# A new opening order with eight early weight slots and a new timetable of the mixed stretches in a two-layer PEER trunk

## What was changed

It gives the opening's dense work, on TensorE, ScalarE and VectorE, another order, with `chunk_order` to match. Eight halves (ZU, ZV, GA0, GA1 of block 1) instead of four go early into slots 1 to 8 of `uv_ring`, each after a chunk of its own, and the gathers into these slots each wait for the use of one half. Early halves no longer take a number in the weight ring. The transposes ahead of the two branch products become functions of their own. In the mixed stretches nearly every place in the three programs moves to another pick number, routes 2 and 3 take two picks between their parts instead of one, and the accumulator is added into `h` ahead of pick 127 of its own step instead of after pick 2 of the next. ScalarE's list changes in the same way as TensorE's; only its opening is shown.

```diff
 ON_DVE_FROM = PICKS - SHARE
-ACC_AT = 3
...
     query = [W_QRY0 + c for c in range(4)]
-    order = [(0, c) for c in dense] + [(1, Q), (1, KV), (0, W_GMLP), (0, W_ATTN), (1, ZU), (0, W_OUT0), (0, W_OUT1),
-                                       (1, ZV)] + [(0, c) for c in query]
-    order += [(1, c) for c in [GA0, GA1, GB0, GB1] + tail + query]
+    order = [(0, c) for c in dense + [W_GMLP, W_ATTN]] + [(1, KV), (0, W_OUT0), (0, W_OUT1), (1, Q), (0, W_QRY0)]
+    order += [(1, ZU), (1, ZV), (0, W_QRY0 + 1), (1, GA0), (1, GA1), (0, W_QRY0 + 2), (0, W_QRY0 + 3), (1, GB0), (1, GB1)]
+    order += [(1, c) for c in tail + query]
     order += [(2, c) for c in dense + tail + query]
     order += [(3, c) for c in dense + tail + query]
     return order
...
 
-EARLY = [2 * NUMBER[1, c] + j for c in (GA0, GA1) for j in range(2)]
-EARLY_AFTER = {(0, KV): 0, (0, ZU): 1, (0, GB1): 2, (0, W_ATTN): 3}
-assert len(EARLY) == WSLOTS and EARLY[-1] == EARLY[0] + WSLOTS - 1
+EARLY = [2 * NUMBER[1, c] + j for c in (ZU, ZV, GA0, GA1) for j in range(2)]
+EARLY_AFTER = {(0, ZV): 0, (0, GA0): 1, (0, GA1): 2, (0, GB0): 3, (0, GB1): 4, (0, W_GMLP): 5, (0, W_ATTN): 6, (1, KV): 7}
+HALVES = [n for n in range(2 * len(ORDER)) if n not in EARLY]
+LOAD_NO = {n: m for m, n in enumerate(HALVES)}
 
 
...
 
-            return uv_ring[:, RING - 1 - i, :, :].rearrange("p r (k n) -> p (r k) n", n=BANK)
+            return uv_ring[:, 1 + i, :, :].rearrange("p r (k n) -> p (r k) n", n=BANK)
...
 
-                if n >= WSLOTS:
-                    sp.wait_ge(w_used, n - WSLOTS + 1)
+                m = LOAD_NO[n]
+                if m >= WSLOTS:
+                    sp.wait_ge(w_used, HALVES[m - WSLOTS] + 1)
                 width = cols_of(c) * (KT if c >= W_QRY0 else KT // 2)
-                sp.dma_start(w_ring[:, n % WSLOTS, 0:width], w_halves[l, 2 * c + j, :, 0:width])\
-                    .then_inc(w_landed[n % WSLOTS], 16)
+                sp.dma_start(w_ring[:, m % WSLOTS, 0:width], w_halves[l, 2 * c + j, :, 0:width])\
+                    .then_inc(w_landed[m % WSLOTS], 16)
 
             def load_early(i):
...
                 if n % TOPK == 0:
                     pool.wait_ge(ids_ready, n // TOPK + 1 if n < R_PICKS else n // R_PICKS + R_HEADS)
-                if n == RING - WSLOTS:
-                    pool.wait_ge(w_used, EARLY[-1] + 1)
+                if 1 <= n < RING:
...
                 if n in EARLY:
-                    pe.wait_ge(early_landed[n - EARLY[0]], 16)
-                    return early_buf(n - EARLY[0])
-                pe.wait_ge(w_landed[n % WSLOTS], 16 * (n // WSLOTS + (1 if n < EARLY[0] else 0)))
-                return w_ring[:, n % WSLOTS, :].rearrange("p (k n) -> p k n", n=cols)
+                    i = EARLY.index(n)
+                    pe.wait_ge(early_landed[i], 16)
+                    return early_buf(i)
+                m = LOAD_NO[n]
+                pe.wait_ge(w_landed[m % WSLOTS], 16 * (m // WSLOTS + 1))
+                return w_ring[:, m % WSLOTS, :].rearrange("p (k n) -> p k n", n=cols)
 
             def project(d, c, dst, lhs, cols):
...
-                if d == 0 and c == 2:
-                    pe.wait_ge(in_out[1], ZV + 1)
+                if d == 0 and c >= 2:
+                    pe.wait_ge(qry_ready, c - 1)
...
@@ -562,89 +573,104 @@
             xm_transposes(0)
             project_in(0, (Q, KV))
             xm_transposes(1)
-            project_in(0, (ZU, ZV))
+            project_in(0, (ZU,))
             qk_transposes(0)
+            project_in(0, (ZV,))
+            scores(0)
             project_in(0, (GA0, GA1))
-            scores(0)
-            project_in(0, (GB0, GB1))
             spatial(0)
             probs_transposes(0)
-            project_in(1, (Q,))
+            project_in(0, (GB0,))
             probs_values(0)
-            project_in(1, (KV,))
+            spat_transposes(0)
+            project_in(0, (GB1,))
+            attn_transposes(0)
             gmlp_branch(0)
             attn_branch(0)
-            project_in(1, (ZU,))
+            project_in(1, (KV,))
             project_out(0)
-            project_in(1, (ZV,))
+            project_in(1, (Q,))
             xf_transposes(0)
             query(0, 0)
             sides(0, 0)
+            project_in(1, (ZU, ZV))
             query(0, 1)
+            sides(0, 1)
+            v_picks(0, 0, 8)
+            project_in(1, (GA0,))
+            v_picks(0, 8, 11)
+            project_in(1, (GA1,))
+            v_picks(0, 11, 15)
             query(0, 2)
-            sides(0, 1)
+            sides(0, 2)
+            v_picks(0, 15, 20)
             query(0, 3)
-            sides(0, 2)
             sides(0, 3)
-            pe.wait_ge(qry_ready, ROUTES)
-            project_in(1, (GA0, GA1))
-            v_picks(0, 0, 8)
+            v_picks(0, 20, 26)
             project_in(1, (GB0,))
-            v_picks(0, 8, 12)
+            v_picks(0, 26, 30)
             project_in(1, (GB1,))
-            v_picks(0, 12, 24)
+            v_picks(0, 30, 33)
             qk_transposes(1)
-            v_picks(0, 24, 35)
+            v_picks(0, 33, 35)
             for e in range(STEPS - 1):
                 d = e + 1
-                if e > 0:
+                if e == 0:
+                    v_picks(0, 35, 44)
+                else:
                     v_picks(e, 0, 8)
                     xm_transposes(d)
                     v_picks(e, 8, 9)
                     project_in(d, (Q,))
-                    v_picks(e, 9, 12)
+                    v_picks(e, 9, 13)
                     project_in(d, (KV,))
-                    v_picks(e, 12, 14)
+                    v_picks(e, 13, 15)
                     project_in(d, (ZU,))
-                    v_picks(e, 14, 17)
+                    v_picks(e, 15, 20)
                     project_in(d, (ZV,))
-                    v_picks(e, 17, 20)
+                    v_picks(e, 20, 24)
+                    project_in(d, (GA0,))
+                    v_picks(e, 24, 28)
...
-                    v_picks(e, 32, 35)
+                    v_picks(e, 39, 44)
                 scores(d)
-                v_picks(e, 35, 37)
+                v_picks(e, 44, 48)
                 spatial(d)
-                v_picks(e, 37, 43)
+                v_picks(e, 48, 54)
                 probs_transposes(d)
-                v_picks(e, 43, 45)
+                v_picks(e, 54, 56)
...
                 project_out(d)
-                v_picks(e, 54, 66)
+                v_picks(e, 67, 75)
                 xf_transposes(d)
+                v_picks(e, 75, 76)
                 query(d, 0)
-                v_picks(e, 66, 70)
+                v_picks(e, 76, 79)
                 sides(d, 0)
                 query(d, 1)
-                v_picks(e, 70, 75)
+                v_picks(e, 79, 85)
                 sides(d, 1)
+                v_picks(e, 85, 88)
                 query(d, 2)
-                v_picks(e, 75, 79)
+                v_picks(e, 88, 92)
                 query(d, 3)
-                v_picks(e, 79, 83)
+                v_picks(e, 92, 97)
                 sides(d, 2)
                 sides(d, 3)
-                v_picks(e, 83, PICKS)
+                v_picks(e, 97, PICKS)
             v_picks(STEPS - 1, 0, PICKS)
...
             take_sides(0, 0)
+            take_z(1, ZU)
+            take_z(1, ZV)
+            gate_exps(0, 0)
             take_query(0, 1)
+            take_sides(0, 1)
+            gelus(0, 0, 2)
+            root()
+            gelus(0, 2, 8)
+            take_gates(1, (GA0,))
+            gelus(0, 8, 10)
+            gate_exps(0, 1)
+            gelus(0, 10, 12)
+            take_gates(1, (GA1,))
+            gelus(0, 12, 14)
             take_query(0, 2)
-            take_sides(0, 1)
-            gate_exps(0, 0)
...
             def merge(d):
-                vec.wait_ge(w_used, halves_used(d, W_ATTN))
-                vec.tensor_tensor(sig[:, 0, :], sig[:, 0, :], ps[:, 4 * BANK:6 * BANK], ALU.mult)
+                vec.wait_ge(in_out[d % BLOCKS], 8 * (d // BLOCKS + 1))
+                vec.wait_ge(w_used, halves_used(d, W_GMLP))
                 link(vec.tensor_tensor(sig[:, 1, :], sig[:, 1, :],
                                        ps[:, gmlp_bank(d) * BANK:(gmlp_bank(d) + 2) * BANK], ALU.mult))
+                vec.wait_ge(w_used, halves_used(d, W_ATTN))
+                link(vec.tensor_tensor(sig[:, 0, :], sig[:, 0, :], ps[:, 4 * BANK:6 * BANK], ALU.mult))
                 vec.tensor_tensor(sig[:, 0, :], sig[:, 0, :], sig[:, 1, :], ALU.add).then_inc(merged, 1)
...
             def take_acc(e):
 
                 hb = h[e % BLOCKS]
-                v_settled(min((e + 1) * PICKS + ACC_AT - BEHIND, TOTAL))
+                v_settled(e * PICKS + ACC_AT - BEHIND)
                 vec.wait_ge(vpe_used, pe_picks((e + 1) * PICKS))
                 link(vec.tensor_tensor(hb[:, :], hb[:, :], acc, ALU.add))
                 vec.sem_inc(acc_taken, 1)
...
+            rope(1)
             gate(0, 0)
```

(185 more changed lines are left out.)

48 lines of the change are left out of this document (25 added, 23 removed).

## The computation

```python
for l in range(DEPTH):                                   # DEPTH = 2, x is 1 x 256 x 1024, float32
    xn = rms_norm(h, norm_mix_g[l])
    q, k, v, z_gmlp, g_a, g_b = jnp.split(xn @ w_in[l], SPLIT_POINTS, axis=-1)
    q, k = partial_rope(q, positions), partial_rope(k, positions)
    attn = sliding_window_attention(q, k, v, attn_sinks[l])          # 8 heads of 64, window 128
    spat = gmlp_spatial_gating(z_gmlp, ln_g, ln_b, w_spatial, b_spatial)   # u * (W_s layer_norm(v) + b)
    merged = sigmoid(g_a) * (attn @ w_attn_branch[l]) + sigmoid(g_b) * (spat @ w_gmlp_branch[l])
    h = h + merged @ w_out[l]
    h = h + peer(rms_norm(h, norm_ffn_g[l]), ...)
return rms_norm(h, final_norm_g)

def peer(xn, ...):                       # for each token
    s1, s2 = both halves of (xn @ w_query) against 128 sub-keys each, 8 heads
    # top 16 of each side, top 16 of their 256 sums: 16 experts a head, 128 picks a token
    experts, gates = ia * 128 + ib, softmax(sc)
    hk = gelu(sum_d(xn * u_tab[experts]))
    return sum_k(gates * hk * v_tab[experts])
```

## Baseline

| what | value |
|---|---|
| time, median of 3 runs | 1730.19 us (1730.07 to 1730.94) |
| profiled execution, its own time | 1728.62 us |
| its span in the profile | 1726.8 us |
| TensorE busy | 1310.9 us (76%) |
| VectorE busy | 1152.1 us (67%) |
| ScalarE busy | 494.1 us (29%) |
| GpSimd busy | 602.6 us (35%) |
| DMA moved | 676.03 MB, mean 391 GB/s |
| the gathers' share of that | 536.90 MB |
| chain that ended last: PE, DMA, DVE | 35%, 32%, 20% |
| mean granted TensorE clock | 0.888 of full speed |

### One profiled run, no edit

The page is one execution under the profiler, slowest core; times in us unless marked ns, Lnnn a source line. Parts: engine busy times, 40 slices in busy tenths (PEclk is TensorE's granted clock), DMA queues, the critical chain, the costliest instruction groups (busy, mean ns, idle before and its releaser), DMA issues.

```text
span 1726.8 us, 13014 instructions
## 1 busy us (share of the span) xinstructions
PE 1310.9 (76%) x3828; PEld 652.9 (38%) x3828; DVE 1152.1 (67%) x2442; ACT 494.1 (29%) x1435; POOL 602.6 (35%) x523
## 2 busy tenths in 40 slices
PE   7998866879767499796967588987886655767664
PEld 3548322437422243343722143443752222222221
DVE  2215699644787867745589786764498789766566
ACT  2301443321233223412233232442232322223222
POOL 0001233332444422322344523233244543554542
PEclk9999888998888799898988789899898878888987
DMA  9886998998999999999999999999899999999996
GB/s 347 284 321 248 362 420 341 384 420 351 417 420 420 420 392 419 420 421 368 414 419 420 420 384 419 420 407 421 356 404 420 420 420 399 382 419 421 420 420 281
DMA packets 96566, 676.03 MB, mean 391 GB/s; under 512 B 12528, under 2 KB 12528, under 8 KB 15344
## 3 DMA queue, kind: packets, MB, share of 16 engines
q0 software_dynamic: 73728, 536.90, 75.6%
q1 hardware_dynamic: 22768, 138.30, 20.7%
HBM read 674.12 MB, written 1.05 MB: 391 GB/s over the span
## 4 chain that ended last, share of the span: by engine, by line
PE 35%; DMA 32%; DVE 20%; issue 6%; ACT 3%; POOL 3%; SPq 0%; POOLq 0%; DVEq 0%
DMA uv_ring<-in_peer_uv,ids 32%; PE ps L404 13%; PE ps L555 10%; DVE uv_ring L1158 7%; PE ps L530 6%; DVE h L1170 4%; PE ps L490 3%; POOL uv_ring L382 3%; PE ps L410 1%; ACT L769 1%; DVE pair_i L1058 1%; DVE pair_i L1061 1%; PE ps L540 1%; DVE pair_s L1060 1%; DVE pair_s L1057 1%
## 5 line engine op out<-in xcount | busy, mean ns | idle before, releaser
L555 PE MATMUL ps<-uv_ring,diag 128*128 128x512 f32 x1488 | 791.9, 684 | 317.6 <-ACT diag L783 277.2
L382 POOL DMA_INDIRECT uv_ring<-in_peer_uv,ids x512 | 601.1, 1174 | 1097.3 <-PE ps L555 702.8
L1158 DVE SCALAR_TENSOR_TENSOR uv_ring<-xf,uv_ring 128x1024 f32<-128x1024 f32 x512 | 623.0, 1225 | 387.5 <-DMA uv_ring<-in_peer_uv,ids 379.5
L555 PEld LDWEIGHTS ps<-uv_ring,diag 128*128 128x128 f32 x1488 | 309.8, 217 | 769.4 <-ACT diag L783 386.8
L769 ACT ACTIVATE acts<-dots 128x2 f32<-128x2 f32 x256 | 52.0, 203 | 856.1 <-DVE uv_ring L1158 855.8
L404 PE MATMUL ps<-w_ring,xT 128*128 128x512 f32 (+1 forms) x608 | 261.9, 587 | 15.5 <-ACT xT L668 10.7
L1170 DVE SCALAR_TENSOR_TENSOR h<-uv_ring,coef,h 128x1024 f32<-128x1024 f32 x140 | 179.3, 1281 | 41.7 <-ACT coef L773 41.4
L404 PEld LDWEIGHTS ps<-w_ring,xT 128*128 128x128 f32 x608 | 118.1, 196 | 152.7 <-issue 132.9
L783 ACT ACTIVATE diag<-ident,coef 128x128 f32<-128x128 f32 x372 | 137.7, 397 | 89.2 <-PE ps L555 81.6
L530 PE MATMUL ps<-xT,w_ring 128*128 128x128 f32 x1024 | 125.7, 287 | 4.5 <-ACT xT L743 4.5
L530 PEld LDWEIGHTS ps<-xT,w_ring 128*128 128x128 f32 x1024 | 124.2, 203 | 7.5 <-ACT xT L743 6.1
(11 more groups left out here) (134 smaller groups left out, 647.5 us busy)
## 6 DMA issues: line engine op xcount, KB each, us to landing
w_ring<-in_w_halves SPq DMA_DIRECT2D x116, 1024.0 KB, 8.7
uv_ring<-in_peer_uv,ids POOLq DMA_INDIRECT x512, 13.8
w_ring<-in_w_halves SPq DMA_DIRECT2D x8, 512.0 KB, 11.1
uv_ring<-in_w_halves SPq DMA_DIRECT2D x4, 1024.0 KB, 8.4
keysT<-in_keys_t SPq DMA_DIRECT2D x2, 1024.0 KB, 11.4
h<-in_x SPq DMA_DIRECT2D x2, 512.0 KB, 7.5
gain_mix<-in_norm_mix_g SPq DMA_DIRECT2D x2, 512.0 KB, 9.6
gain_ffn<-in_norm_ffn_g SPq DMA_DIRECT2D x2, 512.0 KB, 20.2
```

Of the source, the lines that this page charges most:

```text
L382: pool.indirect_dma_start(out=uv_ring[:, n % RING, :, :].rearrange("p t d -> p (t d)"), out_offset=None, in_=peer_uv, in_offset=bass.Indir ...
L555: mm = pe.matmul(acc[:, j * BANK:(j + 1) * BANK], diag[:, i % DIAGS, :], uv_ring[:, n % RING, 1, j * BANK:(j + 1) * BANK], start=(c == 1), ...
L1158: vec.scalar_tensor_tensor(out=row, in0=xf[n // PICKS % BLOCKS][:, :], scalar=1.0, in1=row, op0=ALU.mult, op1=ALU.mult, accum_out=dots[:, ...
```

## Timing with the edit

The kernel now needs 0.66% less time.

| kernel | median us | runs | ratio to the kernel before in the same comparison, 95% interval |
|---|---|---|---|
| before | 1730.13 (1728.62 to 1730.94) | 4 | |
| changed | 1717.83 (1716.46 to 1719.35) | 4 | 0.9934 [0.9921, 0.9946] |

The change makes the kernel 12.3 us faster. The profiled execution took 1719.17 us, with a span of 1717.1 us. First the page after: span, busy times, bytes.

What follows compares the result with a forecast made beforehand. Transfer was taken as the limit: 676 MB at 420 GB/s are 1,610 us, 117 below the 1,726.8 us span. From 1730 us, 11 for the opening and 8 for the mixed stretches gave 1711 us, range 1696 to 1725.

Steps and rivals of the forecast that it cites:

- Direction and limit: Whole span: DMA transfer limits, no byte is saved, only less idle DMA time helps; 0.86 chance of faster.
- Four more early halves put 4 MB, 10 us, into idle transfer time: Opening, 40 to 200 us: eight early halves instead of four fill idle transfer time with 4 MB, 10 us.
- Gathers 5 to 8 wait for GA0 and GA1, so a pause remains: Opening: these gathers wait for GA0 and GA1, which sit behind picks on PE; a loss given no size.
- The first expert ids, which the gathers wait for, come some 12 us earlier: Opening: two block 1 projections (13.8 us of PE) move behind the first query, so ids and routing come 12 us earlier.
- 11 us for the opening: Opening: overlapping gains from early bytes and earlier ids, against a remaining pause, together taken as 11 us.
- Over a quarter of the transfer loss of the mixed stretches back, 8 us, from the timetable: 440 to 1680 us: mixer over 97 picks instead of 83 and earlier accumulator recover 8 of 29 us lost.
- The short wait that the prediction put at each border: Step borders: taking the accumulator one pick before its step's end costs a short PE wait; no separate size.
- The way to the slower side: PE waits at picks, delayed routes: opening loses 3 us instead, borders 5 more, 1738 us; 0.08 chance of slower.
- pushing two queries back would delay routes 2 and 3: Opening, part of the slower case: queries pushed behind delay routes 2 and 3; no size of its own.

## Looking back

### Why the prediction came out right in sum and wrong in its terms

The forecast was 1711 us with a range of 1696 to 1725; the kernel takes 1717.83 us, 12.3 us less than before where 19 us were expected. Direction and limit were right: 676 MB are moved either way, and only idle transfer time was won.

**The main cause.** The new order of the opening brings about 20 us, and its eight early halves take about half of that back. Without any early halves the changed kernel takes 1707.41 us against 1730.67 us for the kernel before without any, 23.3 us, of which the timetable is 3 to 4 if it is worth here what it was worth alone. With all eight the changed kernel takes 1717.83 us, 9 to 10 us more than without any, and 12 to 14 us more than with four (1704.93 us), by the medians or by the ratios.

**Four more early halves put 4 MB, 10 us, into idle transfer time: wrong.** The bytes did move early: 381 instead of 295 GB/s between 40 and 120 us. They were lost again between 120 and 200 us, 209 instead of 289 GB/s, because the halves sat in the slots of gathers 1 to 8. Gather 5 waited 25.28 us and gather 7 another 10.80 us, and VectorE stood 9.77 and 7.93 us at picks whose rows were missing. With four early halves gather 8 left at 148.05 us instead of 187.59. The step that failed was to credit early bytes by their transfer time, although a later stretch had room for them as well: four early halves against none are not shown to gain anything (1704.93 and 1707.41 us, with intervals that overlap).

**Gathers 5 to 8 wait for GA0 and GA1, so a pause remains: right, and much too small.** It was a deduction without a size of its own inside a sum of 11 us, and is the largest loss that was measured in the opening, the 12 to 14 us between eight and four. Multiplying GA0 and GA1 ahead of all picks, with the eight halves kept, gave 1712.44 us, 5.4 us less than the changed kernel.

**The first expert ids, which the gathers wait for, come some 12 us earlier: right in kind, 23.2 us in size** (137.65 against 160.83). The two projections moved behind the query account for 13.8. The kernel before also had 4.36 us of idle TensorE ahead of the transposes of the normalised input, and its first query took 9.0 us where the new one takes 7.4. That leaves some 3 us that were not traced.

**11 us for the opening: the sum holds, 8.8 us by the medians and about 10.7 by the ratio** when only the opening is changed. That is luck: two misjudged terms cancel, an order worth about 20 us and early halves that cost about 10.

**Over a quarter of the transfer loss of the mixed stretches back, 8 us, from the timetable: mis-sized.** With the timetable alone changed the kernel took 1725.55 us, 3.7 us less (about 3.3 by the ratio). The dips at 1200 and 1440 us shrank (353 to 384 and 363 to 420 GB/s), but a new one appeared at 1160 us, where 420 became 317 GB/s in the changed kernel and 322 with the timetable alone. GpSimd's longest wait there, 12.2 us, is for a pick on TensorE, which stands idle for 3.3 us and then runs the attention values for 7.1 us ahead of it; that this causes the dip was not tested. The short wait that the prediction put at each border, for the accumulator, is not seen: none of the four additions of the accumulator has idle time of VectorE ahead of it.

**The way to the slower side** needed the pause to cost more than the order brings. The wait of TensorE at picks while GA0 and GA1 held the slots was there and cost more than the 4 MB were to bring; the order it was set against was worth nearly twice the 12 us given to it. That pushing two queries back would delay routes 2 and 3 did not show: gathers 64 and 96, the first of these routes, start at 357.19 and 471.76 us instead of 372.33 and 480.22.

The Trainium skill, "Perfetto Trace Analysis", section "Optimization Strategy", says that where a kernel has several regimes, interleaving them may help as well as improving each. The trace agrees: in the new order the first coefficients of picks come at 154.45 us, inside the dense opening, where before they came at 190.47, and that order, with its other moves, is worth about 20 us. The same section says that a gap which keeps repeating on the engine that should be saturated can mean too few buffers. The pause here stands in the opening alone, and the number of buffers was nine in each kernel; what differed was who held them.

### What to carry to other kernels

A buffer lent to early loads is paid for by the consumer that needs it next, so ask when its last reader runs and whether that reader stands, in its engine's order, behind work that needs the same buffers; if so, lend fewer or move the reader forward. The same kind of wait can be nearly free in one order and cost 10 us in another: taking away the pause of 21.7 us before gather 5, with the early halves that made it, changed nothing in the old order (1730.67 against 1728.70 us), where no pick could be finished sooner, while in the new order, where picks could, taking the eight halves away made the kernel 9 to 10 us faster. When a change joins a reordering with more prefetch, run each part alone, because a sum that fits can hide two errors.

### What the runs showed of the hardware

TensorE's granted clock was below full in the first query of the kernel before, and full in the new order. Stretches that hold those 64 matmuls, first before:

```profile
core 0: us, PE busy (x) PEld busy (x) DVE busy (x) ACT busy (x) POOL busy (x), PEclk, DMA share, GB/s
139.60:148.50 8.90, 8.90 (x64) 8.74 (x64) 0.00 (x0) 0.00 (x0) 0.00 (x0) 0.82 0.25 86
```

then after:

```profile
118.00:125.30 7.30, 7.30 (x64) 7.16 (x64) 0.00 (x0) 0.00 (x0) 0.00 (x0) 1.00 0.62 237
```

The mean granted clock was 0.82 of 2.4 GHz, so partly at 1.2 GHz, behind idle gaps of 4.36 and 1.11 us on TensorE; in the new order, where only the gap of 1.11 us is left, it was 1.00. The 64 matmuls took 9.0 and 7.4 us. The same holds in every other kernel that was run: the two others with the old order had both gaps and took 9.95 and 10.31 us, and the four others with the new order had the one gap and took 7.41 us. So the new order came with 1.6 us of clock here, on the path to the first ids; that the longer gap is the reason was not tested by itself.

The rate of a busy stretch was 420 GB/s with row gathers and weight halves mixed (600 to 720 us of the changed kernel: 34.6 MB of gathers and 15.7 MB of weights), and the same with gathers almost alone (1500 to 1660 us: 66.6 of 67.2 MB). A gather of 1 MB landed 14.7 us after its issue in the median, where 1 MB at that rate takes 2.5 us, so by estimate five or six were under way. The Trainium skill, "DMA: Bandwidth & Descriptors", section "Bandwidth", has 425 GB/s for transfers of 16 MB; the trace agrees within about 1%, with transfers of 1 MB of which several are under way.
